# A bilinear FFN: bank waits moved to the banks' first writes, a plain second turn, and weight sums made a unit earlier

## Time and profile before

| what | value |
|---|---|
| median of the runs | 2523.0 us |
| the profiled execution | 2522.01 us |
| its span | 2520.2 us |
| granted TensorE clock, mean | 0.995 |
| TensorE busy | 2477.1 us (98%), 10950 matmuls |
| VectorE busy | 1793.4 us (71%) |
| ScalarE busy | 1281.1 us (51%) |
| the chain that ended last | TensorE 93%, VectorE 3%, issue 2%, DMA 1%, ScalarE 1% |
| DMA | 545.32 MB, mean 216 GB/s |

### The profile page before, as it was taken

One profiled execution on the slowest core, in us unless ns is written; L12 is line 12 of the kernel. 1 busy time (PEld: TensorE's weight loads), 2 busy tenths in 40 slices (PEclk: granted clock), 3 DMA queues, 4 the chain that ended last, 5 costly groups with the idle time before them and its releaser, 6 DMA issues.

```text
span 2520.2 us, 28949 instructions
## 1 busy us (share of the span) xinstructions
PE 2477.1 (98%) x10950; PEld 2040.2 (81%) x10950; DVE 1793.4 (71%) x2280; ACT 1281.1 (51%) x1628; POOL 192.0 (8%) x319
## 2 busy tenths in 40 slices
PE   9999999999999999999999999999899999999998
PEld 7888888888888888888888889888687777777777
DVE  6675665664666666665767857675978888889887
ACT  6454444444455453544446546474645555555554
POOL 0010000000010100000001100010100000000000
PEclk9999999999999999999999999999999999999999
DMA  9677666666687867776678855684766666666664
GB/s 334 205 229 216 206 211 209 210 211 200 217 257 236 244 215 233 226 234 217 221 238 236 249 154 173 214 260 156 238 201 201 211 204 204 217 215 200 203 203 148
DMA packets 263739, 545.32 MB, mean 216 GB/s; under 512 B 14896, under 2 KB 21168, under 8 KB 263216
## 3 DMA queue, kind: packets, MB, share of 16 engines
q1 hardware_dynamic: 242432, 477.39, 58.8%
q0 software_dynamic: 21168, 66.08, 9.3%
HBM read 508.29 MB, written 35.13 MB: 216 GB/s over the span
## 4 chain that ended last, share of the span: by engine, by line
PE 93%; DVE 3%; issue 2%; DMA 1%; ACT 1%; POOL 0%; ACTq 0%; DVEq 0%; SPq 0%
PE job L2212 24%; PE job L2218 24%; PE job L2213 24%; PE group L2638 1%; PE group L2637 1%; PE att L2647 1%; PE group L2647 1%; PE att L2637 1%; PE att L2638 1%; PE job L2589 1%; PE job L2590 1%; PE job L2591 1%; PE att L2589 1%; PE att L2590 1%; PE att L2591 1%
## 5 line engine op out<-in xcount | busy, mean ns | idle before, releaser
L1268 DVE TENSOR_TENSOR lo<-raw,hi 128x1024 fp32r<-128x1024 f32 (+1 forms) x720 | 860.2, 1213 | 487.7 <-ACT hi L721 469.0
L721 ACT ACTIVATE hi<-raw 128x1024 fp32r<-128x1024 f32 (+1 forms) x720 | 751.5, 1053 | 849.5 <-PE job L2218 786.0
L2212 PE MATMUL job<-hi,xh 128*128 128x512 f32 (+1 forms) x1632 | 638.0, 391 | 0.9 <-ACT hi L721 0.6
L2213 PE MATMUL job<-hi,xl 128*128 128x512 f32 (+1 forms) x1632 | 632.3, 388 | 0.0
L2218 PE MATMUL job<-lo,xh 128*128 128x512 f32 (+1 forms) x1632 | 433.9, 388 | 0.0
L2212 PEld LDWEIGHTS job<-hi,xh 128*128 128x128 f32 x1632 | 306.4, 188 | 67.2 <-issue 2.5
L2213 PEld LDWEIGHTS job<-hi,xl 128*128 128x128 f32 x1632 | 306.4, 188 | 63.7 <-issue 1.9
L2218 PEld LDWEIGHTS job<-lo,xh 128*128 128x128 f32 x1632 | 305.4, 188 | 62.6
L2212 PE MATMUL job<-hi,ah 128*128 128x512 f32 x832 | 325.9, 392 | 0.0
L2213 PE MATMUL job<-hi,al 128*128 128x512 f32 x832 | 323.8, 389 | 0.0
L2218 PE MATMUL job<-lo,ah 128*128 128x512 f32 x832 | 222.5, 389 | 0.0
(11 more groups left out here) (409 smaller groups left out, 2666.3 us busy)
## 6 DMA issues: line engine op xcount, KB each, us to landing
raw<-in_ret_w_in SPq DMA_DIRECT2D x94, 1024.0 KB, 5.2
raw<-in_pool_w_in SPq DMA_DIRECT2D x64, 1024.0 KB, 5.5
raw<-in_w_down SPq DMA_DIRECT2D x44, 1024.0 KB, 5.2
raw<-in_w_gate SPq DMA_DIRECT2D x80, 512.0 KB, 3.9
raw<-in_w_up SPq DMA_DIRECT2D x80, 512.0 KB, 4.8
raw<-in_ret_w_out SPq DMA_DIRECT2D x32, 1024.0 KB, 5.3
raw<-in_pool_w_out SPq DMA_DIRECT2D x32, 1024.0 KB, 5.7
raw<-in_w_in SPq DMA_DIRECT2D x28, 1024.0 KB, 6.2
```

The source lines that it names most:

```text
L721: act.activation(hi[:, (U.at * 2 + h) % HS, :, 0:n], src, ACT.Copy).then_inc(hi_ready, 1)
L1268: dve.tensor_tensor(lo[:, (U.at * 2 + h) % LS, :, 0:n], src, hi[:, (U.at * 2 + h) % HS, :, 0:n].bitcast(F32), ALU.subtract).then_inc(lo_re ...
L2212: pe.matmul(o, oh[:, kt, ts], w, start=first and k == 0, stop=False)
L2213: pe.matmul(o, ol[:, kt, ts], w, start=False, stop=False)
```

```diff
         TF = TP + 2 * POOL_GROUPS
 
         def ffn_at(i):
-            return Pos(FU - 4 + 12 * i), Pos(FJ - 2 + 4 * i), Pos(TF + i)
-
-        DOWN_U, DOWN_J = FU - 4 + 12 * FC, FJ - 2 + 4 * FC
+            return Pos(FU - 4 + 12 * i), Pos(FJ + 4 * i), Pos(TF + i)
+
+        DOWN_U, DOWN_J = FU - 4 + 12 * FC, FJ + 4 * FC
 
 
         NBIL = len(BILINEAR)
         PLAIN = [v for v in range(KV) if v not in BILINEAR]
+        PAIRED = 2
         E = FJ % 2
         BANK1, BANK6, BANK7 = pair[E][1], pair[1 - E][0], pair[1 - E][1]
         BANK2, BANK4, BANK5, BANK3 = gbank[0], gbank[1], abank[0], abank[1]
 
         def up_count(i, v):
 
-            return 16 * (2 * (i - 1) + v // 4 + 1)
+            return 16 * (2 * (i - PAIRED) + v // 4 + 1)
+
+        def nth(i):
+
+            return i - PAIRED + 1
 
         def sums_at(i, v):
 
-            return NBIL * (i - 1) + BILINEAR.index(v)
+            return NBIL * (i - PAIRED) + BILINEAR.index(v)
 
         def four(U):
...
             for i in range(1, FC):
                 U, _, _ = ffn_at(i)
                 for v in range(KV):
-                    load_pair(U + v, i, v)
+                    if i < PAIRED:
+                        load(U + v, rows((w_gate, w_up)[v // 4][0], 512 * (v % 4), i * NB))
+                    else:
+                        load_pair(U + v, i, v)
                 for j in range(4):
                     load(U + (KV + j), rows(w_down[0], (i - 1) * NB, NB * j))
             for j in range(4):
...
 
             drain(Pos(FJ), Pos(FU + 7), lambda t: sg[:, t, :], RS, ACT.Silu)
 
+            def second_turn():
+
+                U, J, I = ffn_at(1)
+                for n in range(12):
+                    split_hi(U + n)
+                    if 1 <= n <= KV:
+                        tokens_high(n - 1)
+                    if n == 5:
+                        wait_drained(act, J - 3)
+                        drain(J - 2, U + 4, lambda t: sg[:, t, :], RS, ACT.Silu)
+                    if n == 6:
+                        hidden_high(I, ah)
+
             def ffn_turn(i):
                 U, J, I = ffn_at(i)
                 for v in range(KV):
                     pair_high(U + v, i, v, 0)
-                    if v - 1 in BILINEAR:
-                        high_sums(i, v - 1, 1)
+                    if v in BILINEAR:
+                        high_sums(i, v, 0)
                     pair_high(U + v, i, v, 1)
                     if v in BILINEAR:
-                        high_sums(i, v, 0)
-                    if i == 1 and v < 2:
-                        tokens_high(6 + v)
+                        high_sums(i, v, 1)
                     if v == 6:
                         hidden_high(I, ah)
                 U = U + KV
                 split_hi(U)
 
-                act.wait_ge(first_done, i)
-                if i > 1:
-                    act.wait_ge(gate_made, i - 1)
+                act.wait_ge(first_done, nth(i))
+                if i > PAIRED:
+                    act.wait_ge(gate_made, nth(i) - 1)
                 act.activation(p1s[:, :], BANK1[:, :], ACT.Copy).then_inc(first_copied, 1)
                 split_hi(U + 1)
                 if i < FC - 1:
                     split_hi(U + 2)
-                act.wait_ge(gate_made, i)
+                act.wait_ge(gate_made, nth(i))
                 for t in range(TT):
                     ins = act.activation(sg[:, t, :], sg[:, t, :], ACT.Silu, scale=RS[:, t:t + 1])
                 ins.then_inc(gate_ready, 1)
...
                     split_hi(U + 2)
                 split_hi(U + 3)
 
-            for i in range(1, FC):
+            second_turn()
+            for i in range(PAIRED, FC):
                 ffn_turn(i)
+
             def kept_hi(n):
 
                 act.wait_ge(raw_landed[(DOWN_U + n) % RAW], 16 * ((DOWN_U + n) // RAW + 1))
...
                     turn_two(Pos(OUT4_G), Pos(OUT4_Q), 0, gain2, G_FFN)
                 if n in (6, 8, 10):
                     x_crossed(3, n // 2 - 2, gain2, G_FFN)
-                if n >= 6:
-                    tokens_low(n - 6)
-                if n >= 5:
-                    tokens_made(n - 5)
             invert(10)
             dve.wait_ge(rms_ready, 10)
 
 
-            def first_hidden():
-
-                wait_job(dve, Pos(FU + 8))
-                wait_drained(dve, Pos(FJ))
+            def plain_hidden(J, U_end):
+
+                wait_job(dve, U_end)
+                wait_drained(dve, J - 1)
                 for t in range(TT):
-                    ins = dve.scalar_tensor_tensor(fg[:, t, :], pair[(FJ + 1) % 2][t][:, :], RS[:, t:t + 1], sg[:, t, :],
+                    ins = dve.scalar_tensor_tensor(fg[:, t, :], pair[J % 2][t][:, :], RS[:, t:t + 1], sg[:, t, :],
                                                    ALU.mult, ALU.mult)
-                ins.then_inc(drained[(FJ + 1) % 2], 1)
-                wait_drained(dve, Pos(FJ + 1))
-                hidden_blocks(Pos(TF))
+                ins.then_inc(drained[J % 2], 1)
 
             def hidden(i):
 
-                dve.wait_ge(gate_ready, i)
-                dve.wait_ge(up_made, i)
+                dve.wait_ge(gate_ready, nth(i))
+                dve.wait_ge(up_made, nth(i))
                 for t in range(TT):
                     ins = dve.scalar_tensor_tensor(fg[:, t, :], fg[:, t, :], RS[:, t:t + 1], sg[:, t, :],
                                                    ALU.mult, ALU.mult)
...
                 at = slice(2 * part, 2 * part + 2)
                 dve.tensor_tensor(wsl[:, at, :], wsums[:, at, :], wsh[:, at, :].bitcast(F32), ALU.subtract).then_inc(sums_low, 1)
 
-            def bilinear_low(U, i, v):
+            def early_sums(U, i, v):
 
                 n, w = sums_at(i, v), four(U)
                 dve.wait_ge(raw_landed[U % RAW], (U // RAW).value(16, 16))
                 dve.wait_ge(up_landed[U % RAW], up_count(i, v))
+                if n:
+                    dve.wait_ge(sums_low, 2 * n)
                 dve.tensor_tensor(wsums[:, 0:2, :], w[:, 0:4:3, :], w[:, 2, :].unsqueeze(1).broadcast_to([P, 2, NB]),
                                   ALU.add).then_inc(sums13_made, 1)
-                low_of(U, 0, slice(0, 2))
+
+            def sum_two(U, i, v):
+
+                n, w = sums_at(i, v), four(U)
                 dve.wait_ge(sums13_made, n + 1)
                 dve.tensor_tensor(wsums[:, 2, :], wsums[:, 0, :], w[:, 3, :], ALU.add).then_inc(sum2_made, 1)
-                low_sums(i, v, 0)
                 dve.wait_ge(sum2_made, n + 1)
                 dve.tensor_tensor(wsums[:, 3, :], wsums[:, 2, :], w[:, 1, :], ALU.add).then_inc(sum4_made, 1)
+
+            def bilinear_low(U, i, v):
+
+                low_of(U, 0, slice(0, 2))
+                low_sums(i, v, 0)
                 low_of(U, 1, slice(1, 2))
 
             def partial_sums(i):
 
-                dve.wait_ge(first_copied, i)
-                dve.wait_ge(seventh_done, i)
+                dve.wait_ge(first_copied, nth(i))
+                dve.wait_ge(seventh_done, nth(i))
                 then(dve.tensor_tensor(u2[:, :], BANK6[:, :], p1s[:, :], ALU.add))
                 dve.tensor_tensor(u3[:, :], BANK7[:, :], u2[:, :], ALU.add).then_inc(seventh_read, 1)
 
             def gate_sums(i, U_end):
 
                 wait_job(dve, U_end)
-                dve.wait_ge(seventh_read, i)
+                dve.wait_ge(seventh_read, nth(i))
                 dve.tensor_tensor(sg[:, 0, :], BANK2[:, :], p1s[:, :], ALU.add)
                 dve.tensor_tensor(sg[:, 1, :], BANK4[:, :], u3[:, :], ALU.add).then_inc(gate_made, 1)
                 dve.tensor_tensor(fg[:, 1, :], BANK5[:, :], u3[:, :], ALU.subtract)
                 then(dve.tensor_tensor(u2[:, :], BANK5[:, :], u2[:, :], ALU.subtract))
                 dve.tensor_tensor(fg[:, 0, :], BANK3[:, :], u2[:, :], ALU.add).then_inc(up_made, 1)
 
+            def start_next(U, i):
+
+                if i < FC and 0 in BILINEAR:
+                    early_sums(U, i, 0)
+                    sum_two(U, i, 0)
+
+            def second_turn():
+
+                U, J, I = ffn_at(1)
+                for n in range(8):
+                    split_lo(U + n)
+                    if n == 1:
+                        plain_hidden(J - 3, U)
+                        wait_drained(dve, J - 3)
+                        hidden_blocks(Pos(TF))
+                    if n == 5:
+                        wait_drained(dve, J - 2)
+                    if n == 6:
+                        hidden_low(I, al, ah)
+                    if n:
+                        tokens_low(n - 1)
+                    tokens_made(n)
+                U = U + KV
+                split_lo(U)
+                tokens_low(7)
+                plain_hidden(J - 1, U)
+                split_lo(U + 1)
+                wait_drained(dve, J - 1)
+                hidden_blocks(I)
+                for j in range(1, 4):
+                    if j > 1:
+                        split_lo(U + j)
+                    if j == 3:
```

(62 more changed lines are left out.)

## The result

The changed kernel takes 2488.5 us (median of 4 runs, 2488.30 to 2489.03) against 2523.4 us before (median of 4 runs, with one more than in the table of before): a ratio of 0.9862, 95% interval 0.9844 to 0.9879, or 34.9 us less where 26 were forecast. The profiled execution took 2489.03 us with a span of 2487.2 us, 33.0 us less than the span before.

What follows compares the result with a forecast made beforehand. TensorE was taken to bound the stage, idling only where gate and up turns begin. Nine waits 17.5 us plus second turn 8.6 gave 26, so 2523 - 26 = 2497 us, range 2490 to 2507.

Steps and rivals of the forecast that it cites:

- A plain second turn removes the 9.8 us pause and 1.5 us of slow matmuls, and costs 2.7 us for 12 more matmuls, net 8.6: FFN's second turn: starting in the bank ScalarE drains early saves 9.8 and 1.5 us, 12 more matmuls cost 2.7: net 8.6.
- The nine waits of 2.44 us shrink to about 0.5 us a turn: Nine later FFN turn starts: sums fill VectorE's idle time, TensorE starts on bank 1; 22.0 minus 4.5 gives 17.5 us.
- The slow matmuls behind a pause are counted for the second turn's pause alone: Behind the second turn's 9.8 us pause: eight matmuls 0.42 us apart, costing 1.5 us; none priced behind the nine waits.
- VectorE could miss TensorE in all 36 bilinear units and cost 44 us: Bilinear units: longer VectorE chain misses TensorE by 1.22 us in all 36, 44 us, giving 2536 us; chance of slower 0.03.

## Why the forecast had the mechanism and missed the size

The change made the kernel 34.9 us faster, from 2523.4 to 2488.5 us, because TensorE, which bounds it, no longer pauses where a turn of gate and up products begins: 31.8 us of listed waits there fell to 0.3 us, with about 0.6 us a turn left from start to start. With the pauses went spells of half clock behind some of them, about 1.6 us each, which the forecast left out behind nine of the ten pauses. The forecast was 2497 us, 26 us less, with 2490 to 2507 as its range.

The kernels below have the change in part. The nine turns are the last nine, with bilinear units in all of the kernels; the waits and the slow spells are those of the profiled execution.

| kernel | median us | pause at each of nine turns, us | slow spells behind the nine |
|---|---|---|---|
| before | 2523.4 | 2.44 | 4 |
| bank waits at the first writes alone | 2510.0 | 1.04, and 0.58 in the third unit | 0 |
| plain second turn alone | 2511.5 | 2.44 | 4 |
| plain second turn, early sums, all bank waits ahead of the first product | 2521.2 | 2.99 | 7 |
| plain second turn, bank waits at the first writes | 2501.8 | 1.04, and 0.58 in the third unit (in eight turns) | 0 |
| all three | 2488.5 | 0.31, and 0.27 in the third unit (in eight turns) | 0 |

- *A plain second turn removes the 9.8 us pause and 1.5 us of slow matmuls, and costs 2.7 us for 12 more matmuls, net 8.6.* Right in what it removes, and short by 1.2 us. Made alone it took 9.8 us off the profiled span and 11.1 us off the median, and left the nine other waits at 22.0 us.
- *The nine waits of 2.44 us shrink to about 0.5 us a turn.* Right. What is left is 0.31 us at the first write of the bank whose down result VectorE adds last, and 0.27 us in the turn's third unit (in eight of the nine turns). A turn takes 63.80 us, and before, at full clock, 65.65: 1.85 us gained, where 22.0 minus 4.5 over nine turns is 1.94.
- *The slow matmuls behind a pause are counted for the second turn's pause alone.* This step failed: "the slow matmuls after the pause, 0.42 us apart" were priced behind the 9.8 us pause and left out of the term for the nine shorter ones. In the profile of before, four of the nine pauses of 2.44 us were followed by them too, and such a turn took 67.25 us and not 65.65. Four times 1.6 us is 6.4 us. With nine times 1.85 us that makes 23.1 us, and the profiled spans of the kernel with the second turn alone (2510.4 us) and of the whole change (2487.2 us) differ by 23.2, where 17.5 were forecast. With the 6.4 us added, the sum would have come to about 2490.5 us. Of the 8.8 us that the forecast lacked (34.9 against 26.1), 5.7 lie here, 1.2 in the second turn, and 1.9 between the medians and the profiled spans.
- *The slow spells belong to the pauses.* When the wait for the last down result was put back ahead of the first product and nothing else was touched, pauses of 2.99 us came back, seven of nine with a slow spell, and the kernel took 2521.2 us. A turn without a spell then took 66.22 us, 2.42 more than in the changed kernel, and one with a spell 67.78: nine times 2.42 and seven times 1.56 are 32.7 us, as much as its median lies above that of the changed kernel. Where pauses were 1.04 us, none had a spell.
- *VectorE could miss TensorE in all 36 bilinear units and cost 44 us.* It did not: the only trace of it is the 0.27 us in the third unit of eight turns.

The granted clock in those spells is the lower of its two levels, 1.2 against 2.4 GHz: it was 0.52 in the 2.5 us behind the first pause of 2.99 us. Matmuls start 0.42 to 0.43 us apart there, and 0.227 us apart in the plain units after them. The Trainium skill, "TensorE: Matmul & The Clock Gate", Part 1, gives 426.7 ns from start to start at the low level for 512 columns, and 215.7 ns at the high one. The trace agrees with the first; for the second it has 227 ns, and that decides.

The parts don't add up one by one, because one resource, VectorE's order of work, feeds all of them. The bank waits moved alone gained 0.28 us a turn at full clock, as the second pair of sums was not ready: most of the 12.6 us came from the four slow spells that went, and from turn 1, where 9.8 us of waiting became 6.3. VectorE's new order, with the early sums and the last accumulation in the second unit, ends that accumulation later, so with the old place of the wait it lengthens the pause from 2.44 to 2.99 us and costs 9.8 us (2511.5 to 2521.2). With the new place of the wait the same order is worth 13.3 us (2501.8 to 2488.5). What the early sums give without the new place of the accumulation was not measured.

The medians differ by 34.9 us and the profiled spans by 33.0, because the profiled execution of before, 2522.0 us, was 1.4 us under its median and that of the changed kernel 0.5 us over. No run here shows why one pause is followed by the low clock and the next of equal length is not. Open too is how many slow spells each other execution had: their mean clocks are on record (0.994 to 0.995 for before, 0.999 for the changed kernel), their spells are not.

## What to carry to other kernels

Price a pause of the bounding TensorE from start to start and with the granted clock behind it: look at the stretch after every pause of a group, not after the longest alone, since busy time shows nothing. A wait moved to the first write that needs it pays only as far as the next input is ready, so move the producer's order together with it: here the moved wait alone gained 0.28 us a turn at full clock, and the early producer without the moved wait cost 9.8 us.

## What the runs showed of the hardware

Pauses of equal length don't all cost the same. Of nine pauses of 2.44 us four were followed by the low clock, in each of two kernels; of nine of 2.99 us seven; and of nine of 1.04 us none, in each of two kernels. Single pauses of 9.8 us (before) and 4.7 us (the bank waits moved alone) were followed by it too. Which of the nine had it differed from kernel to kernel. A slow spell cost 1.6 us behind a pause of 2.44 us and as much behind one of 2.99 us.
